# Two transformer layers with sparse experts: head norms gathered at attention's end, and a routing that works on unnormalised rows

### What is the reference?

```python
h = rmsnorm(x, g1) * (1 + scale1) + shift1            # modulated by w_mod of c, or of c_ctx for context
p = h @ w_in                                          # q, k, v, u, v_b, x_c, z, gates
y_a = rmsnorm(diff_attention(q, k, v), g_diff) * (1 - lam_init)      # 4 heads of 128
y_b = u * (w_s @ rmsnorm(v_b) + b_s)                                  # chunks of 128
y_c = (rmsnorm(mlstm_forward + mlstm_backward, g) + skip * xconv) * sigmoid(z)   # 4 heads, chunks of 128
merged = sum(sigmoid(gate_b) * (y_b @ w_branch_b))    # three branches, 512 -> 1024
x = x + gate1 * (merged @ w_out)
h = rmsnorm(x, g2) * (1 + scale2) + shift2
g_star = argmax(h @ w_rg + b_rg)                      # 1 of 4 groups
eid, wt = top2(h @ w_re + b_re, inside g_star)        # 2 of its 8 experts
x = x + gate2 * sum(wt * expert(h, eid))              # silu(h @ w_gate) * (h @ w_up) @ w_down
# after both layers: rmsnorm(x, g_fin) of the latent tokens
```

### What does the change do?

- The head norms of attention are all taken after the last unit (one root for all tiles), and the tiles are then turned one after the other, in two banks.
- `hss`, the squares of the mLSTM output, are computed inside the last units; the third branch waits for each head of it instead of for all.
- ACT scales each finished chunk of the residual by `(1 + scale2) * g2` only. The logits are taken from that, chunk by chunk, between the chunks of the output projection; what the shift and the bias add to them is summed once (`route_bias_sums`). The root is taken of one value per token, and multiplies logits and turned rows afterwards.
- The shift row goes to DRAM element by element during attention, and is spread from there over all partitions (1 MB) after the merge.
- The places of the first 32 blocks are computed before the rest of the table; the gather waits for `h2` tile by tile; the SP queue waits for the table only after the experts.

```diff
                 pe.wait_ge(*since(at_nd[l], i + 1))
-                if i >= 1:
-                    pe.wait_ge(*since(at_y[l], i))
+                if i >= 2:
+                    pe.wait_ge(*since(at_y[l], i - 1))
                 for h in range(H):
-                    last = tr(bank[2][:, P * h:P * h + P], oN[:, h, :])
+                    last = tr(bank[2 + i % 2][:, P * h:P * h + P], oraw[:, i, h, :])
                 last.then_inc(at_oT[l].sem, 1)

...
                     if i == 4 and seg == 0:
-                        att_oT(l, len(UNITS[l]) // H - 1)
+                        for j in range(len(TILES[l])):
+                            att_oT(l, j)
...
+            def route_bias_sums(l):
+
+                wr = par("w_route", KC, GROUPS + E)
+                for w in range(l, 2):
+                    for k in range(KC):
+                        last = mm(bank[2][:, (GROUPS + E) * w:(GROUPS + E) * (w + 1)],
+                                  modT[:, l, 3 * KC + k, w:w + 1].to_broadcast([P, P]), wr[:, k, :], start=k == 0, stop=k == KC - 1)
+                last.then_inc(ro_br[l].sem, 1)
+
+            def logits(l, k):
...
+                pe.wait_ge(*since(n2_u[l], k + 1))
+                n = len(TILES[l])
+                for i, t in enumerate(TILES[l]):
+                    last = mm(bank[0][:, nr * i:nr * i + nr], scaled[:, k, P * t:P * t + P], wr[:, k, :],
+                              start=(k, i) == (0, 0), stop=(k, i) == (KC - 1, n - 1))
+                if k == KC - 1:
+                    last.then_inc(ro_mm[l].sem, 1)
+
+            def token_sums(l):
+
+                pe.wait_ge(*since(n2_ac[l], KC - 1))
+                for i in range(len(TILES[l])):
+                    last = mm(bank[3][:, i:i + 1], nbuf2[:, 1536 + P * i:1536 + P * (i + 1)], ones[:, 0:1])
+                last.then_inc(n2_mm[l].sem, 1)
...
+            def h2_turn(l, i):
+
+                t = TILES[l][i]
+                if i == 3:
+                    pe.wait_ge(*since(h2_row[l], 2))
                 for k in range(KC):
-                    pe.wait_ge(*since(h2_ready[l], k + 1))
-                    last = mm(bank[0][0:nr, 0:NT[l]], wr[:, k, :], hT[:, k, T0[l]:T], start=k == 0, stop=k == KC - 1)
-                last.then_inc(ro_cm[l].sem, 1)
-                pe.wait_ge(*since(ro_cc[l], 1))
-                for i in range(len(TILES[l])):
-                    last = tr(bank[1][:, nr * i:nr * i + nr], lgT[:, P * i:P * i + P])
-                last.then_inc(ro_mm[l].sem, 1)
...
+                    last = tr(psum[:, 512 * H2_BANK[i] + P * k:512 * H2_BANK[i] + P * (k + 1)],
+                              scaled[:, k, P * t:P * t + P])
+                last.then_inc(h2_T[l].sem, 1)
...
                 pe.wait_ge(*since(ro_m[l], 1))
...
+                mm(bank[1][:, 0:E * n], const("tri_x"), flat(0, n), start=True, stop=n == 1)
+                for i in range(1, n):
+                    mm(bank[1][:, E * i:E * n], ones, flat(0, n - i), start=False, stop=i == n - 1)
...
+            def block_bases(l):
                 pe.wait_ge(*since(ro_obl[l], 1))
...
+                    if ready:
+                        pe.wait_ge(*since(ready, i + 1))
...
             def moe(l):
-                pe.wait_ge(*since(h2_row[l], len(TILES[l])))
                 pe.wait_ge(*since(mo_oh[l], 1))
-                moe_rows(l, 0, mo_xs[l])
+                moe_rows(l, 0, mo_xs[l], h2_row[l])
+                block_bases(l)
...
-                    if u >= H and u % H == 0:
-                        att_oT(l, u // H - 1)
...
+                            if by_head:
+                                pe.wait_ge(*since(ml_y[l], H * (1 - l) + k + 1))
                             last = mm(bank[BRB[s][b]][:, 0:NT[l]], w[:, WC * b + k, :], y[:, k, t0:T],
...
-                pe.wait_ge(*since(ml_y[l], 2 - l))
                 pe.wait_ge(*since(br_done[l], 2))
                 for s in range(2):
-                    branch(s, (2,)).then_inc(br_mm[l].sem, 1)
+                    branch(s, (2,), s == 0).then_inc(br_mm[l].sem, 1)
...
+                route_bias_sums(l)
+                pe.wait_ge(*since(br_done[l], BRG + 1))
...
+                        if (c, k) == (0, KC - 1):
+                            pe.wait_ge(*since(br_done[l], BRG + 2))
...
                     last.then_inc(wo_mm[l].sem, 1)
-                norm(nbuf2[:, 1536:1536 + NT[l]], NT[l], bank[3], n2_ac[l], n2_mm[l])
-                route(l)
-                h2_rows(l)
+                    if c >= 1:
+                        logits(l, c - 1)
+                logits(l, KC - 1)
+                token_sums(l)
+                for i in range(2):
+                    h2_turn(l, i)
                 positions(l)
+                for i in range(2, len(TILES[l])):
+                    h2_turn(l, i)
                 moe(l)
                 combine(l)
...

+            def scale_and_squares(l):
+
+                n = NT[l]
+                for c in range(KC):
+                    act.wait_ge(*since(res1[l], c + 1))
+                    for w in range(l, 2):
+                        last = fn(scaled[:, c, 256 * w:256 * w + 256], xT[:, c, 256 * w:256 * w + 256], ACT.Copy, scale=normA[:, c, w:w + 1])
+                    done(last, n2_u[l].sem)
+                    if c < KC - 1:
+                        if c >= 2:
+                            act.wait_ge(*since(n2_ac[l], max(c - 2, 1)))
+                        done(fn(cut(nbuf2, 512 * (c % 2), n), xT[:, c, T0[l]:T], ACT.Square, scale=D ** -0.5), n2_sq[l].sem)
+                root(rst[:, 0:len(TILES[l])])
+
             def modulate(t0, t1, scaled, ready, shift, factor):
...
-                h = UNITS[l][u][0]
-                done(fn(osq, bank[7][:, 0:P], ACT.Square, scale=DV ** -0.5, accum=oss[:, h:h + 1]), at_sq[l].sem)
-                if h == H - 1:
-                    root(orms)
+                i, h = u // H, u % H
+                done(fn(osq, bank[7][:, 0:P], ACT.Square, scale=DV ** -0.5, accum=oss[:, i, h:h + 1]), at_sq[l].sem)
+                if u == len(UNITS[l]) - 1:
+                    root(orms[:, 0:len(TILES[l]), :])

...
                 if i == 0:
                     act.wait_ge(*since(mixg_mm[l], WC))
-                done(fn(yaT[:, :, P * t:P * t + P], cut(bank[2], 0, H, P), ACT.Copy, scale=gvec[:, 0:1]), at_y[l].sem)
+                done(fn(yaT[:, :, P * t:P * t + P], cut(bank[2 + i % 2], 0, H, P), ACT.Copy, scale=gvec[:, 0:1]), at_y[l].sem)

             def ml_features(l, seg):

                 for i in range(NFA):
+                    if seg == 0 and i == 4:
+                        for j in range(len(TILES[l])):
...
-                for i, t in enumerate(TILES[l]):
-                    act.wait_ge(*since(h2_T[l], i + 1))
-                    b = 4 + 2 * (i % 2)
-                    done(fn(hT[:, :, P * t:P * t + P], cut(psum, 512 * b, KC, P), ACT.Copy), h2_row[l].sem)
+                scale_and_squares(l)
                 act.wait_ge(*since(ro_ei[l], 1))
                 done(fn(ro["ge"][l], ro["ge"][l], ACT.Exp), ro_ex[l].sem)
                 act.wait_ge(*since(ro_ei[l], 2))
...
+                done(V.tensor_copy(oraw[:, u // H, h, :], bank[7][:, 0:P]), at_on[l].sem)
+                if u == len(UNITS[l]) - 1:
+                    n = len(TILES[l])
+                    rstd(orms[:, 0:n, :], oss[:, 0:n, :])
+                    for i in range(n):
+                        done(V.tensor_tensor(oraw[:, i, :, :], oraw[:, i, :, :], bc(orms[:, i, :].unsqueeze(2), P, H, P), ALU.mult), at_nd[l].sem)
...
+                        link(V.tensor_tensor(hsq, hsum[:, t, :, :], hsum[:, t, :, :], ALU.mult))
+                        link(V.tensor_reduce(hss[:, t, :], hsq, AX, ALU.add))
...
                 dve.wait_ge(*since(ml_hr[l], 4 * (i + 1)))
-                for t in range(2):
-                    link(V.tensor_tensor(hsq, hsum[:, t, :, :], hsum[:, t, :, :], ALU.mult))
-                    link(V.tensor_reduce(hss[:, t, :], hsq, AX, ALU.add))
-
...
                                                 xs[:, h, :].rearrange("p (t e) -> p t e", t=2), ALU.mult, ALU.add))
-                chain()
-                dve.wait_ge(dense_out, chunk_no(l, first_group("z") + 1))
-                done(V.scalar_tensor_tensor(zT[:, :, sl], zT[:, :, sl], 1.0, yt, ALU.add, ALU.mult), ml_y[l].sem)
+                    V.scalar_tensor_tensor(zT[:, h, sl], zT[:, h, sl], 1.0, yt[:, h, :], ALU.add, ALU.mult).then_inc(ml_y[l].sem, 1)

             def first_of(o, idx, x, big, iota, n, m):
...
-                logits = cut(bank[1], 0, n, GROUPS + E)
                 dve.wait_ge(*since(ro_mm[l], 1))
-                free(V.tensor_tensor(lg, logits[:, :, 0:GROUPS], bc(br[:, 0:GROUPS].unsqueeze(1), P, n, GROUPS), ALU.add))
-                done(V.tensor_tensor(le, logits[:, :, GROUPS:], bc(br[:, GROUPS:].unsqueeze(1), P, n, E), ALU.add), ro_in[l].sem)
-                dve.wait_ge(*since(ro_in[l], 1))
+                logits = cut(bank[0], 0, n, nr)
```

(134 more changed lines are left out.)

55 lines of the change are left out of this document (20 added, 35 removed).

### What does the profiler show before the change?

The page is one execution under the profiler, slowest core; times in us unless marked ns, Lnnn a source line. Parts: engine busy times, 40 slices in busy tenths (PEclk is TensorE's granted clock), DMA queues, the critical chain, the costliest instruction groups (busy, mean ns, idle before and its releaser), DMA issues. The chain is left out here.

```text
span 2261.3 us, 23114 instructions
## 1 busy us (share of the span) xinstructions
PE 2004.9 (89%) x8626; PEld 1032.3 (46%) x8626; DVE 718.7 (32%) x1652; ACT 468.3 (21%) x899; POOL 44.0 (2%) x64
## 2 busy tenths in 40 slices
PE   6999989889997899999998599989787988888884
PEld 2556444565443333333333358777674333333332
DVE  2894223365324211111111595324633111111112
ACT  4111133322003111111111401332202211111111
POOL 1010000000000000000000210000000000000000
PEclk8999999999998999999999799999897999999997
DMA  9772111100352599999996564321071999999993
GB/s 388 267 279 93 56 56 56 38 19 29 144 189 109 237 429 428 429 428 428 429 428 252 179 256 168 112 93 38 29 302 79 402 428 429 428 429 428 429 428 143
DMA packets 64896, 565.97 MB, mean 250 GB/s; under 512 B 7616, under 2 KB 7616, under 8 KB 30912
## 3 DMA queue, kind: packets, MB, share of 16 engines
q1 hardware_dynamic: 51216, 510.87, 55.3%
q0 software_dynamic: 13616, 54.27, 6.5%
HBM read 543.35 MB, written 21.76 MB: 250 GB/s over the span
## 5 line engine op out<-in xcount | busy, mean ns | idle before, releaser
L657 PE MATMUL psum<-hT,ring 128*128 128x512 f32 (+1 forms) x1664 | 586.4, 511 | 17.0 <-ACT hT L1179 9.0
L657 PEld LDWEIGHTS psum<-hT,ring 128*128 128x128 f32 x1664 | 317.9, 194 | 257.1 <-issue 230.2
L657 PE MATMUL psum<-slotA,mix 128*64 128x512 f32 x1536 | 345.5, 599 | 22.1 <-DMA slotA<-w_up_dram 20.6
L657 PE MATMUL psum<-slotB,mix 128*64 128x512 f32 x1536 | 344.5, 597 | 19.4 <-DMA slotB<-w_up_dram 18.4
L1179 ACT ACTIVATE mix<-psum 128x512 f32<-128x512 f32 (+2 forms) x290 | 149.5, 538 | 971.4 <-PE psum L657 933.7
L657 PEld LDWEIGHTS psum<-slotA,mix 128*64 128x64 f32 x1536 | 113.1, 138 | 227.7 <-issue 227.7
L657 PEld LDWEIGHTS psum<-slotB,mix 128*64 128x64 f32 x1536 | 113.2, 137 | 224.7 <-issue 224.7
L1879 DVE TENSOR_TENSOR mix<-mix,psum 64x512 f32<-64x512 f32 x64 | 44.3, 691 | 489.1 <-ACT mix L1179 489.1
L1901 DVE CUSTOM_DVE_ANT_0 slotB<-slotB,slotA 128x1024 f32<-128x1024 f32 x160 | 183.7, 1218 | 26.0 <-ACT slotA L1179 25.9
L657 PE MATMUL psum<-hT,mix 128*64 128x512 f32 x768 | 180.1, 602 | 9.3 <-DVE mix L1875 9.3
L2003 DVE COPY mix<-psum 128x512 f32<-128x512 f32 x64 | 44.3, 692 | 379.3 <-PE psum L657 379.3
(11 more groups left out here) (195 smaller groups left out, 1013.3 us busy)
## 6 DMA issues: line engine op xcount, KB each, us to landing
slotA<-w_gate_dram SPq DMA_DIRECT2D x32, 2048.0 KB, 9.9
slotA<-w_up_dram SPq DMA_DIRECT2D x32, 2048.0 KB, 14.4
slotA<-w_down_dram SPq DMA_DIRECT2D x32, 2048.0 KB, 11.4
slotB<-w_gate_dram SPq DMA_DIRECT2D x32, 2048.0 KB, 10.1
slotB<-w_up_dram SPq DMA_DIRECT2D x32, 2048.0 KB, 14.5
slotB<-w_down_dram SPq DMA_DIRECT2D x32, 2048.0 KB, 11.4
ring<-win_dram SPq DMA_DIRECT2D x52, 1024.0 KB, 4.9
slotB<-wmod_t_dram POOLq DMA_DIRECT2D x40, 1024.0 KB, 7.1
```

What stands on the lines that cost most here:

```text
L657: return nc.tensor.matmul(o, a, b, start=start, stop=stop)
```

### How long did it take before?

| what | value |
|---|---|
| median of 3 runs | 2265.91 us |
| profiled execution | 2263.04 us, span 2261.3 us |
| PE busy | 2004.9 us (89%), 8626 matmuls, granted clock 0.956 |
| DVE busy | 718.7 us (32%) |
| ACT busy | 468.3 us (21%), of it 68 table loads, 87.2 us |
| moved by DMA | 565.97 MB, mean 250 GB/s; about 428 GB/s while experts stream |

### Faster or slower?

New time over old: 0.9695, so faster.

The changed kernel takes 2195.57 us (median of 4 runs, 2191.4 to 2198.71) against 2264.99 us before (4 runs): 69.4 us less, ratio 0.9695, interval 0.9676 to 0.9714. Forecast were 2225 us, 40.5 less, in a range from 2212 to 2241. Its profiled execution took 2198.71 us, the span is 2197.0 us.

A forecast was written before the change was run, and what follows sets the result against it. Between attention's end and the first expert a chain through PE, DVE and ACT was taken to bound the kernel, afterwards transfers. Savings of 19.5 + 12 + 6 + 3 = 40.5 us gave 2225 us, range 2212 to 2241.

The forecast's parts named there:

- one step priced 0 us: In attention: root and table changes lost between tiles, against normalisations and turns in a row at its end, taken as even.
- routing: From the output projection's end to the first gather: net 19.5 us saved in layer 0 and 12 in layer 1.
- mLSTM and third branch: Third branch, awaited by head, starts about 2.5 us earlier and earlier squares save something: 3 us a layer, 6 in all.
- The clock: At the gathers of 5.42 and 3.70 us: shorter pauses keep PE's granted clock up, giving back some 3 us together.
- another term: The saving of some 3 us from PE's granted clock staying up, which was placed at the two gathers.
- ring loads: At the third branch and earlier squares: these loads may take back part of the 6 us saved there.
- The forecast 15 us: Layer 0, what stays before the gather: residual 0.9, squares to root 3.3, logits 1.0, top-two 6.4, positions 2.3, one-hot 1.1.
- Layer 1's forecast 13 us: Layer 1, from 1710.9 to 1737.78: the 26.9 us before the gather become 13.
- 4.5 and 2: Small logit matmuls moved into the output projection lengthen it by about 4.5 us in layer 0 and 2 in layer 1.
- 39.2 - 15 - 4.5: Layer 0's net: PE's 39.2 us wait, less 15 us that stay and 4.5 us added to the projection, given as 19.5.
- The way to the other side: Shift row's store or 1 MB spread lands after routing, holding both layers' rows over 20 us each: 2272 us; slower 0.02.
- One for one: From expert 0's start to the end, both layers: whatever starts expert 0 earlier comes off the end in full.

### Why was the prediction wrong?

**The direction held, and one step priced 0 us was worth 22.8.** Forecast were 40.5 us less, measured are 69.4, with 2195.57 us instead of 2225. By runs with parts undone, routing makes 33.6 of the 69.4 us, attention 22.8, mLSTM and third branch 10.3. The main cause of the miss is attention. The forecast set the roots and table changes that it loses between tiles against the normalisations and turns that it gets in a row at its end, and called that even. With attention's old order put back alone the kernel took 2218.33 us instead of 2195.57.

**Why attention was not even.** The error was to count work instead of asking who waits at the place it is taken from. Inside the loop DVE, after a tile's fourth head, waited for ACT's root (1.68 us, a load of ACT's function table of 1.28 among it) and normalised (0.69 us) before it took the maximum of the next unit's scores (a unit is one head of one tile). ACT needs that maximum for its exponentials, loaded its other table ahead of them (1.28 us), and PE needs their result. This path was 4.12 us longer than in the changed kernel; PE's filler chunk (input-projection products put between the units) covered 1.04 of it, PE stood for 3.08 us, and the granted clock of the unit was 0.78 instead of 1.00: 15.8 us instead of 9.5. Four such places made 18.9 us. At attention's end the same work delays nothing comparable: the mLSTM's first k row came 9.9 us after the last head's copy, against 9.1 before, in layer 0, and 7.9 against 10.8 in layer 1. With root and normalising back in the loop, and the turns left at the end, the kernel took 2215.39 us, 19.8 of the 22.8. With only the table loads back (68 instead of 60), so that DVE did not wait for them, it took 2196.4, not told apart from the changed kernel. So the cause is root and normalising in DVE's order in front of the next unit; the turns in the loop are about 3 us, within the noise of the times, and loads that DVE doesn't wait for cost nothing that could be told apart. The loads inside the wait do count: they are 2.56 of the 4.12 us by which the path was longer. What DVE's wait would cost without them no run shows; by these numbers only some 0.5 us of pause would be left, an estimate.

**The clock was placed wrongly.** The forecast gave it 3 us, at the two gathers. From gather to the third expert's load 14.9 us became 13.8 in layer 0 and 16.3 became 15.3 in layer 1, so 2 of the 3 came. Ahead of the gather in layer 0 the granted clock was even lower than before (0.58 against 0.74). What the forecast left out is that the clock also gives time back where short pauses vanished in the middle of dense work: the 16 first products of the third branch took 7.11 us instead of 9.77 in layer 0, and the stretch of attention there rose from 0.97 to 1.00. Over the whole span, by an estimate from the mean granted clocks (0.956 and 0.967), 54 us fewer were run at 1.2 instead of 2.4 GHz. The Trainium skill, "TensorE: Matmul & The Clock Gate", section "What's actually happening", says that the throttled state is the default and that activity lifts it; the traces agree as far as the clock fell behind each of these pauses.

**mLSTM and third branch, priced 3 us a layer, were worth 10.3** (2205.88 us with them undone alone; 11.2 when attention was undone too). The mechanism was right in layer 0: PE's pause before the third branch shrank from 3.73 to 1.13 us. What was mis-sized is the work behind it: with all heads awaited in the changed kernel the pause was 3.16 us and the 16 products took 10.01 instead of 7.11, which the forecast had left to another term. The split over the layers was wrong: by the traces layer 0 holds 8.5 us, 4.7 of them from awaiting by head, and layer 1 next to nothing. The merge's first gate product came 2.7 us sooner after the turns there, but the last residual came 401.7 us after the layer's first input load with it and without; the forecast had said that ring loads could take part back, and what took it back here wasn't tried. Nor was it tried how the other 3.8 us in layer 0 are divided between the earlier squares and the context segment's later root.

**The routing was right in sum.** Priced 31.5 us net, 34.5 with the clock; by itself it made the kernel before 33.6 us faster (2229.53 against 2263.17). The forecast 15 us from last residual to gather in layer 0 are 18.6. The one-hot was ready after 16.5, and for the other 2.1 us PE was still at the turns of the last two tiles, which stand in its order ahead of the gather and ran at the lower clock: 3.68 us for 16. Layer 1's forecast 13 us are 12.8. The stretch from merge to last residual, with the small logit matmuls in it, grew by 3.6 us in layer 0 and 1.1 in layer 1, where 4.5 and 2 were said. Two readings of the forecast were loose without moving its result: 39.2 - 15 - 4.5 is 19.7 and not 19.5 us, and PE did not wait through those 39.2 us but was busy for 20.3 of them, with the stages that the change shortens or moves.

**The way to the other side didn't come.** The shift row was feared to land late and hold each layer by over 20 us, for 2272 us; two times 20 on top of 2225 give 2265, and 2272 would need over 23 a layer. In the changed kernel the first row operation follows its predecessor on DVE after 0.03 us in both layers, so it never waited for that transfer.

**One for one held.** The forecast let an earlier start of the experts come off the end one for one. Layer 0's third expert's load was issued 39.8 us earlier and layer 1's first head came 40.7 us earlier; layer 1's third load was issued 67.1 us earlier and the span ended 64.3 us earlier, so 2.8 us were given back in between.

### What carries over to other kernels?

Work that an engine does in order between two rounds of a pipelined loop is priced by the round behind it, not by its own length: ask what the next round's first instruction on that engine waits for, and how long the slack (here PE's filler chunk) lasts. A pause of 3 us of PE in dense work made its unit 6.3 us longer with four turns in it and 4.7 without, as idle time and in clock, so several short pauses can outweigh one long stage. A cheap run that adds only the suspected cost (here the table loads) keeps one from blaming it because its sum happens to fit; then look where that cost stands, since the same load was free beside DVE's work and counted in full inside its wait.

### What did the runs show of the hardware?

PE pauses of 3.0 to 3.7 us were followed by products at the lower clock level (after 3.73 and 3.16 us, 16 products in 9.77 and 10.01 us, the later ones at the upper level again), one of 1.13 us was not (7.11 us). Eight more table loads of 1.28 us that DVE didn't wait for left the kernel's time at 2196.4 against 2195.57 us, and the activation behind a load began 0.01 to 0.02 us after it.
